# A hybrid decoder layer on one core: turned groups also in the upper score banks, squares summed on GpSimd before TensorE, and the first head's copies moved to ScalarE

### What does this kernel compute?

```python
def rms_norm(x, g):
    y = xf * lax.rsqrt(jnp.mean(xf * xf, axis=-1, keepdims=True) + EPS)
    return (y * g).astype(x.dtype)

def layer_front(x, c, pos, ...):
    mod = jax.nn.silu(c) @ w_ada + b_ada
    sh1, sc1, g1, sh2, sc2, g2 = jnp.split(mod[:, None, :], 6, axis=-1)
    xn = rms_norm(x, norm1_g) * (1 + sc1) + sh1
    qa, ka, va, qb, kb, vb, iq, ik, iw = split_proj(xn @ w_in)
    ...                                   # norms and rotary embedding of q and k

# mixer A (8 heads): dilated windows, merged by their softmax denominators
# mixer B (8 heads, 2 of keys and values):
#   I[t,s] = sum_h w[t,h] relu(q_idx[t,h] . k_idx[s]); the 256 largest causal s of each t are attended

def layer_back(x, oa, ob, mods, w_out, norm2_g, w_gate_up, w_down):
    o = jnp.concatenate([oa, ob], axis=-1)
    x = x + g1 * (o @ w_out)
    xn = rms_norm(x, norm2_g) * (1 + sc2) + sh2
    gate, up = jnp.split(xn @ w_gate_up, 2, axis=-1)
    return x + g2 * ((jax.nn.silu(gate) * up) @ w_down)
```

### What does the change do?

- Attention: `home` holds the four banks and the upper halves of both wide tiles. A group that is turned while the head is in its rows 0 to 3 may also go to one of these halves, which the scores of rows 4 to 7 alone use. The scores of rows 4 and 5 wait until what lay there has been copied out.
- Front: ScalarE copies both halves of the first head's queries and keys. The search begins two units earlier, over 75 slots instead of 73, with one step more, and some preparations stand ahead of it. The split of the next weights comes at the third unit in place of the fifth, GpSimd's part of it in two halves.
- Back: GpSimd adds the squares of rows 0 to 6 up in SBUF; TensorE multiplies that sum by the ones once, ahead of the last third of the last row, and the squares of the last row once.

Left out of the diff are four places of the kind `bank[fbank[x]]` to `home[fbank[x]]` and a semaphore.

```diff
...
     BITS = 31
-    NSLOT = 9 * (NTILE + 1) - 5 - 3
-    OPENING = 9
+    SEARCH_FROM = 1
+    NSLOT = 9 * (NTILE + 1) - 5 - 1
+    OPENING = 10
     NSTEPS = OPENING + 2 * BITS + 2 + 7
...
     for q in range(BITS):
-        tallies_after.setdefault(slot_of(OPENING - 1 + 2 * q) + 4, []).append(q)
+        tallies_after.setdefault(slot_of(OPENING - 1 + 2 * q) + SEARCH_FROM + 1, []).append(q)
 
...
              "ada4", "pages0", "ada5", "ada6", "pages1", "ada7"]
-    AFTER_SAMPLE = 3
     x_bank = [(bank[2], bank[3]), (wide[0][:, 0:512], wide[0][:, 512:1024])]
...
     EARLY_SPLIT = 2
-    SPLIT_AT = 4
+    SPLIT_AT = 2
 
...
                             y = t - FIRST_TURN_AT
-                            act.wait_ge(S["filled"], 2 * y + 1)
-                            act.activation((S["qS"], S["kH"], S["kL"])[y][0][:, 0:512], bank[2][:],
-                                           ACT.Copy).then_inc(S["act_out"], 1)
+                            for half, out in enumerate((S["act_out"], S["dve_out"])):
+                                act.wait_ge(S["filled"], 2 * y + half + 1)
+                                act.activation((S["qS"], S["kH"], S["kL"])[y][0][:, 512 * half:512 * half + 512],
+                                               bank[2 + half][:], ACT.Copy).then_inc(out, 1)
                         if u == len(units) - (NTILE + 1) + FIRST_SPLIT_AT:
...
                                    whi[:, c % 2, :, 0:w].bitcast(F32), ALU.subtract).then_inc(wlo_done, 1)
+
+            def split_half(n, half):
+                c = proj_no[n]
+                k = slice(4 * half, 4 * half + 4)
+                pool.wait_ge(whi_done, c + 1)
+                low = pool.tensor_tensor(wlo[:, c % 2, k, :], raw[:, n % 3, k, :],
+                                         whi[:, c % 2, k, :].bitcast(F32), ALU.subtract)
+                if half == 1:
+                    low.then_inc(wlo_done, 1)
 
...
                         rotate(u)
-                    if t == SPLIT_AT and q + 1 < len(ns):
-                        split_w(ns[q + 1])
+                    if t in (SPLIT_AT, SPLIT_AT + 1) and q + 1 < len(ns):
+                        split_half(ns[q + 1], t - SPLIT_AT)
                     if u == len(units) - (NTILE + 1) + FIRST_SPLIT_AT:
...
                                 ALU.add).then_inc(ix_acc, 1)
+                link(v.tensor_scalar(mask_b[:, moff[0]:moff[0] + P], causal[:], 1.0, None, ALU.mult))
+                link(v.memset(mask_b[:, moff[1]:moff[1] + P], 0.0))
+                link(v.tensor_scalar(mask_b[:, moff[1] + P:moff[1] + 2 * P], causal[:], 1.0, None, ALU.mult))
+                v.wait_ge(ix_acc, 49)
+                count_positive(6, 7)
 
...
             def causal_scores():
-                v.wait_ge(ix_acc, 49)
+                v.wait_ge(ix_acc, 48)
                 for a in range(6):
...
                     link(v.tensor_tensor(sco[:, d0:d0 + P], sco[:, d0:d0 + P], causal[:], ALU.add))
-                link(v.tensor_scalar(mask_b[:, moff[0]:moff[0] + P], causal[:], 1.0, None, ALU.mult))
-                link(v.memset(mask_b[:, moff[1]:moff[1] + P], 0.0))
-                link(v.tensor_scalar(mask_b[:, moff[1] + P:moff[1] + 2 * P], causal[:], 1.0, None, ALU.mult))
                 link(v.memset(cand[:, 0:4], 1 << 30))
...
             steps += [causal_scores, lambda: count_positive(0, 3), lambda: count_positive(3, 5),
-                      lambda: count_positive(5, 7), signs, lambda: orient(0, 2), lambda: orient(2, 4),
+                      lambda: count_positive(5, 6), sample_row, signs, lambda: orient(0, 2), lambda: orient(2, 4),
                       lambda: orient(4, 5), lambda: orient(5, 7)]
...
                         u = proj_no[n] * (NTILE + 1) + t
-                        if u - NIDX == AFTER_SAMPLE:
-                            sample_row()
-                        if u - NIDX >= AFTER_SAMPLE:
-                            search(u - NIDX - AFTER_SAMPLE)
+                        if u - NIDX >= SEARCH_FROM:
+                            search(u - NIDX - SEARCH_FROM)
                         scale(u - 1)
...
             joined()
-            for y in range(3):
-                v.wait_ge(S["filled"], 2 * y + 2)
-                v.tensor_copy((S["qS"], S["kH"], S["kL"])[y][0][:, 512:1024], bank[3][:]
-                              ).then_inc(S["dve_out"], 1)
 
...
 
-    fbank, after, group_after = [], [], {}
+    fbank, after, group_after, score_after = [], [], {}, {}
+    home = bank + [wide[0][:, 512:1024], wide[1][:, 512:1024]]
     user = {}
...
     for n in range(LAST):
+        h, i = divmod(n, NTILE)
+        if i in (4, 5):
+            score_after[n] = user.get(i)
+        upper = ((4,), (4, 5), (4, 5), (5,))[i] if i < 4 else ()
         k, s = divmod(n - (TURN + 4), 4)
...
         for x in at_step[n]:
-            place(x, (2, 3, 1 - k % 2) if busy and s >= SPARE_FROM else (2, 3))
+            place(x, ((2, 3, 1 - k % 2) if busy and s >= SPARE_FROM else (2, 3)) + upper)
 
...
                 kind, a, b = fills[x]
-                dst = bank[fbank[x]]
+                dst = home[fbank[x]]
                 read(after[x])
...
                     pe.wait_ge(s_max, n - 1)
+                if i in (4, 5):
+                    read(score_after[n])
                 L = (i + 1) * P
...
                     scores(n)
+                else:
+                    pe.wait_ge(s_max, min(n - 1, NSTEP))
                 todo = list(value_work[n])
...
                     e.wait_ge(s_mm, NTILE * (user + 1))
-                e.activation(dst[r][:, 512 * half:512 * half + 512], bank[fbank[x]][:], ACT.Copy).then_inc(act_out, 1)
+                e.activation(dst[r][:, 512 * half:512 * half + 512], home[fbank[x]][:, 0:512], ACT.Copy).then_inc(act_out, 1)
 
...
     sq = T.at("sq2", [P, 3, THIRD], F32, T.end)
-    hlo = T.at("hlo", [P, 2, TOK], F32R, T.end - 4 * 3 * THIRD)
+    sqsum = T.at("sqsum", [P, 3, THIRD], F32, T.end)
+    hlo = T.at("hlo", [P, 2, TOK], F32R, T.end - 8 * 3 * THIRD)
     assert T.end <= PERS_END, T.end
...
 
-            def sums(d):
+            def sums(last):
                 for th in range(3):
-                    pe.wait_ge(sq_done, 3 * d + th + 1)
-                    pe.matmul(pb[4 + th][:, 0:THIRD], ones[:], sq[:, th, :], start=(d == 0),
-                              stop=(d == KD - 1)).then_inc(ssq, 1)
+                    if last:
+                        pe.wait_ge(sq_done, 3 * (KD - 1) + th + 1)
+                    else:
+                        pe.wait_ge(sq_sum, 3 * (KD - 3) + th + 1)
+                    mm = pe.matmul(pb[4 + th][:, 0:THIRD], ones[:], (sq if last else sqsum)[:, th, :],
+                                   start=not last, stop=last)
+                    if last:
+                        mm.then_inc(ssq, 1)
 
...
                     mm.then_inc(op_mm, 1)
-                if d:
-                    sums(d - 1)
-            sums(KD - 1)
+                    if u == 3 * KD - 2:
+                        sums(False)
+            sums(True)
 
...
                     act.wait_ge(x1_done, m + 1)
-                    if m >= 3:
-                        act.wait_ge(ssq, m - 2)
-                    act.activation(sq[:, th, :], x1[:, d, third(th)], ACT.Square).then_inc(sq_done, 1)
+                    if d >= 2:
+                        act.wait_ge(sq_sum, 3 * (d - 2) + th + 1)
+                    act.activation((sq if d else sqsum)[:, th, :], x1[:, d, third(th)], ACT.Square).then_inc(sq_done, 1)
             for th in range(3):
-                act.wait_ge(ssq, 3 * (KD - 1) + th + 1)
+                act.wait_ge(ssq, th + 1)
                 act.activation(rstd[:, third(th)], pb[4 + th][:, 0:THIRD], ACT.Sqrt, scale=1.0 / D,
...
 
+            def add_squares(d):
+                for th in range(3):
+                    pool.wait_ge(sq_done, 3 * d + th + 1)
+                    pool.tensor_tensor(sqsum[:, th, :], sqsum[:, th, :], sq[:, th, :], ALU.add).then_inc(sq_sum, 1)
+
             for d in range(KD):
                 split_out(d)
+                if d >= 3:
+                    add_squares(d - 2)
                 if d == 6:
                     split_gate_up(0, 0)
+            add_squares(KD - 2)
             split_gate_up(0, 1)
...
```

More of the change, by code:

```diff
@@ L1856, in evac @@
                     return
-                src = bank[fbank[x]]
+                src = home[fbank[x]]
                 act.wait_ge(filled, x + 1)
@@ L1925, in evac @@
                     o = oT[:, a, 512 * b:512 * b + 512]
-                    v.tensor_tensor(o, o, src[:], ALU.mult).then_inc(dve_out, 1)
+                    v.tensor_tensor(o, o, src[:, 0:512], ALU.mult).then_inc(dve_out, 1)
                 else:
@@ L1933, in evac @@
                         v.wait_ge(s_mm, NTILE * (user + 1))
-                    v.tensor_copy(dst[r][:, 512 * b:512 * b + 512], src[:]).then_inc(dve_out, 1)
+                    v.tensor_copy(dst[r][:, 512 * b:512 * b + 512], src[:, 0:512]).then_inc(dve_out, 1)
```

(1 more changed line is left out.)

### What does the profiler show before the change?

One profiled execution on the slowest core, in us unless ns is written; L12 is line 12 of the kernel. 1 busy time (PEld: TensorE's weight loads), 2 busy tenths in 40 slices (PEclk: granted clock), 3 DMA queues, 4 the chain that ended last, 5 costly groups with the idle time before them and its releaser, 6 DMA issues.

```text
span 1799.4 us, 29717 instructions
## 1 busy us (share of the span) xinstructions
PE 1616.9 (90%) x10786; PEld 1516.5 (84%) x10786; DVE 883.5 (49%) x1998; ACT 679.6 (38%) x1777; POOL 571.3 (32%) x715
## 2 busy tenths in 40 slices
PE   4696899898958888887699799999999999999998
PEld 3594688898947777775499699999999999999998
DVE  1904888889958888885511721312312303303214
ACT  4414647677327778773311511111021021121111
POOL 2344165657234334302112142232142232232310
PEclk7798999999979999998799899999999999999999
DMA  7700033433432212004620131011111111111002
GB/s 252 259 25 6 24 100 103 162 120 109 146 123 68 90 36 90 7 6 151 218 76 13 47 94 48 24 57 37 46 47 47 47 47 47 47 47 35 12 1 97
DMA packets 138046, 135.30 MB, mean 75 GB/s; under 512 B 7230, under 2 KB 126958, under 8 KB 137303
## 3 DMA queue, kind: packets, MB, share of 16 engines
q1 hardware_dynamic: 111190, 106.43, 18.6%
q10 hardware_dynamic: 25104, 24.64, 4.2%
q0 software_dynamic: 1648, 2.89, 0.5%
HBM read 115.29 MB, written 27.04 MB: 79 GB/s over the span
## 4 chain that ended last, share of the span: by engine, by line
PE 48%; DVE 2%; ACT 1%; DMA 1%; issue 0%; SPq 0%; DVEq 0%; ACTq 0%
PE bank L2395 28%; PE wide L2411 14%; PE bank L2374 5%; PE wide L2358 1%; DVE xn L2626 0%; DVE alo L2636 0%; DVE rstd L2610 0%; DMA out_y_p<-yn 0%; DMA ow<-in_w_out 0%; ACT ahi L2511 0%; DVE yn L2680 0%; ACT gwh L2469 0%; PE bank L2435 0%; ACT L2483 0%; ACT L2501 0%
## 5 line engine op out<-in xcount | busy, mean ns | idle before, releaser
L2647 DVE TENSOR_TENSOR hf<-bank,sg 128x352 f32<-128x352 f32 x66 | 34.6, 525 | 464.6 <-PE bank L2395 455.4
L2556 POOL TENSOR_TENSOR hlo<-hf,hhi 128x352 fp32r<-128x352 f32 x66 | 62.7, 951 | 504.8 <-ACT hhi L2485 504.8
L2395 PE MATMUL bank<-ahi,gwh 128*128 128x352 f32 x1056 | 196.4, 328 | 11.2 <-DVE hf L2647 6.6
L2660 DVE SCALAR_TENSOR_TENSOR x<-wide,modT,x 128x352 f32<-128x352 f32 (+1 forms) x264 | 151.2, 573 | 97.0 <-PE wide L2411 97.0
L2395 PE MATMUL bank<-ahi,gwl 128*128 128x352 f32 x1056 | 194.2, 326 | 0.0
L2395 PE MATMUL bank<-alo,gwh 128*128 128x352 f32 x1056 | 192.3, 324 | 2.0 <-DVE alo L2636 2.0
L2395 PEld LDWEIGHTS bank<-ahi,gwh 128*128 128x128 f32 x1056 | 176.4, 190 | 14.0 <-DVE hf L2647 6.9
L2395 PEld LDWEIGHTS bank<-alo,gwh 128*128 128x128 f32 x1056 | 174.5, 189 | 2.7 <-DVE alo L2636 2.7
L2395 PEld LDWEIGHTS bank<-ahi,gwl 128*128 128x128 f32 x1056 | 176.6, 191 | 0.0
L2411 PE MATMUL wide<-hlo,dwh 128*128 128x352 f32 x528 | 171.3, 325 | 0.0
L2411 PE MATMUL wide<-hhi,dwl 128*128 128x352 f32 x528 | 170.4, 323 | 0.0
(11 more groups left out here) (347 smaller groups left out, 3454.7 us busy)
## 6 DMA issues: line engine op xcount, KB each, us to landing
gw<-in_w_gate_up SPq DMA_DIRECT2D x44, 512.0 KB, 5.1
raw<-in_w_ada ACTq DMA_DIRECT2D x14, 1024.0 KB, 9.4
dw<-in_w_down SPq DMA_DIRECT2D x22, 512.0 KB, 3.6
raw<-in_w_ada SPq DMA_DIRECT2D x10, 1024.0 KB, 7.4
raw<-in_w_in ACTq DMA_DIRECT2D x8, 1024.0 KB, 6.3
scr_x<-xT SPq DMA_DIRECT2D x1, 4224.0 KB, 18.1
xnat<-in_x_prompt SPq DMA_DIRECT2D x8, 512.0 KB, 5.4
scr_q<-ubuf SPq DMA_DIRECT2D x32, 128.0 KB, 1.8
```

The lines of the kernel that those rows point to most:

```text
L2395: mm = pe.matmul(pb[2 * s + side][:, 0:THIRD], a[r][:, k, side, :], b[:, k, third(th)], start=(p == 0 and k == 0), stop=(p == 2 and k == K ...
L2556: pool.tensor_tensor(hlo[:, r, third(th)], hf[:, (3 * r + th) % 2, :], hhi[:, r, third(th)].bitcast(F32), ALU.subtract).then_inc(h_lo, 1)
L2647: v.tensor_tensor(hf[:, s, :], pb[2 * s + 1][:, 0:THIRD], sg[:, s, :], ALU.mult).then_inc(h_mul, 1)
L2660: ins = v.scalar_tensor_tensor(out=x1[:, d, cols], in0=src[:, 0:n], scalar=modT[:, 40 + d, 0:1], in1=x1[:, d, cols], op0=ALU.mult, op1=ALU ...
```

### How long did it take before?

| | |
|---|---|
| time before, median of three runs | 1804.33 us (1802.76 to 1805.11) |
| the profiled execution | 1800.94 us, span 1799.4 us |
| granted TensorE clock, mean of the span | 0.957 |
| busy, share of the span | TensorE 90%, VectorE 49%, ScalarE 38%, GpSimd 32% |
| 700 to 760 us (attention, mixer B) | TensorE 53.21 us busy, VectorE 49.69, ScalarE 46.72 |
| 910 to 1000 us (output projection) | TensorE 87.21 us busy, VectorE 14.96, GpSimd 16.57 |
| chain of waits that ended last, by line | 28% L2395 and 14% L2411 (the SwiGLU products), 5% L2374 (output projection), 1% L2358 (sums of squares) |

### Faster or slower?

Run time stayed within half a per cent, down by 0.39%.

The kernel with the change takes 1795.58 us, median of six runs (1792.88 to 1797.43); before, beside it, 1803.55 us (1800.72 to 1805.11). The ratio is 0.9961, 95% interval 0.9951 to 0.9972: 8 us faster, where 31 us were forecast.

What follows compares the result with a forecast made beforehand. TensorE, 90% busy, was taken to set the time almost everywhere. Back 10.6, front 7.5 and attention 13 us summed to 31 us, giving 1773 us, with a range from 1760 to 1788.

Steps and rivals of the forecast that it cites:

- Back: Output projection to norm: six of seven sums of squares, 1.77 us each, leave the chain, GpSimd hiding the additions; 10.6 us.
- The end of the front: First queries' copy to first scores: ScalarE's copying removes TensorE's 10.0 us wait; scores start near 515, 7 to 8 us gained.
- One premise: End of the front: VectorE's last search steps keep their slots, with the search ending at 512.5 us.
- The rest of the front: Front, weight splits: splitting the next weights earlier may give 1 or 2 us more, not counted in the sum.
- Attention, the term that was mis-sized: Attention, turned groups and values: upper halves remove 13 of TensorE's 20.6 us of waits; part returns as waits for maxima.
- The strongest way to a slower time: Attention, rows 4 and 5: scores wait for upper-half copies, 32 us over 16 heads, giving 1818 us; slower overall 0.03.

### Why was the prediction right in the back and wrong in the front and in attention?

The kernel became 8 us faster, not 31. **The main cause: in the front the earlier weight split put ScalarE's wait for a slow store, beside a 1 MB weight load, ahead of copies for which TensorE waits; TensorE's last projections came 17 us later, in larger part because its clock fell after these waits. In attention the added banks only moved TensorE's wait.** With the load issued one unit later and everything else as changed, the kernel took 1780.25 us, 15 us less, and the first scores started 23 us earlier. That the sign came out right rests on the back and on the end of the front alone: their 9.9 and 11.7 us made up for a loss of 17 us in the rest of the front and 3 us in attention.

**Back, right.** Six sums of squares of 1.77 us each were to leave the chain, 10.6 us. The stretch from the sample tokens' output to the norm's root went from 118.13 to 108.27 us, 9.9 us, and the output projection runs through for 91.76 us; one sum of 1.77 us is left inside it.

**The end of the front, right in kind and too small.** The scores were to start 7 to 8 us earlier, because TensorE no longer waits 10.0 us for VectorE's copy. From the turning of the first queries to the first scores the time went from 23.69 to 12.00 us, 11.7 us less. But the scores did not start near 515 us, as forecast: they started at 527.87. One premise was that the search keeps its end; its last step began at 524.56 in place of 512.15 us, since all of the front was late (behind the turning of the first queries it came sooner, 8.7 us in place of 13.2). That starting the search earlier gives something was not counted; with the search put back the kernel took 1803.21 us, 8 us more.

**The rest of the front, the step that failed.** The earlier splits were taken as a gain of 1 or 2 us that need not be counted. They did take a wait away: before, TensorE stood 14.6 us in all (200 to 500 us) at the first products of new chunks of weights (1 MB each), which began 0.10 us behind the end of GpSimd's split at the four places that were read. The prediction looked at who waits for the split and not at what would then stand where in the order of ScalarE and GpSimd. In the kernel before, ScalarE waited some 3 us for GpSimd's split before each load of the next 1 MB of weights. The store that it needed next had landed meanwhile, so it made its copies of the modulation rows (`modn`, which TensorE multiplies next), and only behind them came a long wait for a store, 3.8 to 5.8 us. With the change the load goes out at once, GpSimd finishes the unit to be stored later, and the long wait, 3.9 to 6.4 us, comes ahead of the copies. At the place that was read the store took up to 4.9 us in place of a median of 1.8, and ScalarE waited 6.15 us. ScalarE's waits for stores hardly grew (43.4 us in place of 38.2, 240 to 500 us), but TensorE now waited 22.0 us for the copies, in six waits, where it had been 1.8.

TensorE's listed waits in 200 to 500 us went only from 22.1 to 28.2 us in all. Most of the loss is the clock: five of the six waits were followed by a stretch at half clock, and the granted clock was 0.92 in place of 0.97 from 240 to 490 us, which is some 12 us (an estimate: 0.05 of 250 us). The first queries were turned at 515.87 us in place of 498.92.

With the split put back the waits for the copies fell to 2.1 us, the scores started 10 us earlier and the kernel took 1790.14 us. With the split left early and the load moved one unit back these waits were 13.2 us, the granted clock from 350 to 420 us was 1.00 in place of 0.90, and the scores started 23 us earlier. So, as far as these runs show, the larger part of the loss is not the time of the split itself but the load behind it. That the split has no part is not shown: in this run too GpSimd came to the unit to be stored 1.2 us later than ScalarE at the place that was read, because the split stands ahead of that unit. What makes up the whole of the remaining 13.2 us is open, and so is what the later load would give the kernel before.

**Attention, the term that was mis-sized.** TensorE waited 16.8 us at the turned groups and 3.8 us at the values, and 13 of the 20.6 us were to go. The wait at the turned groups did go, to 0.3 us, but all of it came back, and not at the maxima, as the prediction allowed for, but at the values: 23.1 us. Attention became 3 us longer, about what two more heads with a fall of the clock cost (some 1.4 us each, see the last section). The term that was to be 13 us was nothing: a wait for a free bank was taken for a lack of banks. The bank was late because VectorE was, and VectorE's order of work in rows 0 to 3 did not change. The timeline of one head before, from the maxima of row 1 to the low parts that the values need:

```profile
661.48 0.41 DVE L1948 CUSTOM_DVE_ANT_0 smx<-wide,mask_a 128x256 f32<-128x256 f32 x1
...
661.82 1.20 DVE L1918 TENSOR_TENSOR pL<-bank,pH 128x512 fp32r<-128x512 f32 x2
662.93 0.55 DVE L1948 CUSTOM_DVE_ANT_0 smx<-wide,mask_a 128x384 f32<-128x384 f32 x1
...
663.43 1.29 DVE L1918 TENSOR_TENSOR pL<-bank,pH 128x512 fp32r<-128x512 f32 x2
```

And with the change:

```profile
667.06 0.42 DVE L1963 CUSTOM_DVE_ANT_0 smx<-wide,mask_a 128x256 f32<-128x256 f32 x1
...
667.40 0.69 DVE L1933 TENSOR_TENSOR pL<-wide,pH 128x512 fp32r<-128x512 f32 x1
668.00 0.55 DVE L1933 TENSOR_TENSOR pL<-bank,pH 128x384 fp32r<-128x384 f32 x1
668.47 0.55 DVE L1963 CUSTOM_DVE_ANT_0 smx<-wide,mask_a 128x384 f32<-128x384 f32 x1
...
668.94 1.29 DVE L1933 TENSOR_TENSOR pL<-bank,pH 128x512 fp32r<-128x512 f32 x2
```

Back to back in both: 3.24 us before (661.48 to 664.72) and 3.17 after (667.06 to 670.23), and TensorE's values start 0.10 and 0.14 us behind the end. In this head TensorE had stood 0.45 and 0.25 us before; now it had turned the groups earlier and then stood for 1.07 us in one piece. Without the upper halves, and all else as changed, attention took 302.1 us and the kernel 1792.31 us, the same within the intervals. With half of VectorE's low parts left out in rows 5 to 7 of most heads, attention became 11 us shorter, and as much without the halves (1784.88 and 1785.52 us): what counts there is VectorE's work with ScalarE's high parts ahead of it, not the number of banks. The wait at the values stayed all the same, at 18.2 us with the halves.

**The strongest way to a slower time, wrong.** The scores of rows 4 and 5 were to wait for the copies of what lay in their upper halves. No such wait shows in the changed kernel's trace: at the scores TensorE waits 3.5 us once, ahead of the first ones, for GpSimd.

### What carries over to other kernels?

Before a wait is taken away from an engine that also issues transfers, look at what goes out earlier when it is gone, what small transfer will meet it, and what stands behind the wait for that transfer in the engine's order; the remedy here was to move one issue by one unit. A wait for a free buffer is not yet a lack of buffers: follow it to the engine that frees them, and if that engine works back to back, another buffer only moves the wait to the next place where its result is needed.

### What did the runs show of the hardware that was not expected?

A wait costs TensorE more than its length, but not every time. In the run with the late load TensorE made nothing from about 565.6 to 567.5 us, and 1 us stretches behind it show it at half of its clock (1.2 of 2.4 GHz) until about 571 us (stretch, length, busy us with instructions of TensorE, its weight loads, VectorE, ScalarE and GpSimd, then granted clock, DMA share, GB/s):

```profile
566.00:567.00 1.00, 0.00 (x0) 0.00 (x0) 1.00 (x3) 0.22 (x2) 1.00 (x2) 1.00 0.04 12
568.00:569.00 1.00, 1.00 (x7) 1.00 (x6) 0.38 (x1) 0.10 (x2) 1.00 (x2) 0.50 1.11 334
570.00:571.00 1.00, 1.00 (x6) 0.90 (x5) 0.56 (x1) 0.53 (x2) 0.86 (x1) 0.51 1.10 277
571.00:572.00 1.00, 1.00 (x12) 1.00 (x10) 0.84 (x4) 0.96 (x4) 0.00 (x0) 1.00 1.14 307
```

The wait at the same place of another head in the changed kernel, 1.95 us before 664.19, was not followed by a fall. In the front of the changed kernel a wait of 3.16 us was not followed by one either, and one of 1.96 us was. Heads with a fall took 20.4 to 20.6 us in place of 19.0, or 18.3 in place of 17.0, from one last maximum to the next: behind the first scores there was one such head before and one without the upper halves, three in the changed kernel, and nine each with the split put back and with the late load, whose attention took 312.9 and 315.2 us. That is why the profiled executions of those two gained less in the time than at the first scores. What decides between a fall and none is open; these two kernels were not tried without the upper halves.
